# Output product: the samples' memory attention between the tiles of its second half, own buffers for the second weights, and the MLP's first slices amid the last norms

## The edit

The second half of `w_out` gets buffers `wo1H` and `wo1L` of its own, and is split while the first half is multiplied. The first tile's products wait for each slice of the merged rows in turn. The second half takes the samples' tile first, and steps of the samples' memory attention (transposed keys, queries, scores, values) stand between its later tiles on each engine; `hT` and the attention's buffers lie elsewhere, and the `cq` units make queries of the prompt alone. The first MLP weights are loaded and split after the `cq` units. Two of the three token ranges of the MLP's first unit are multiplied ahead of the transposes of the last two norms. The diff, cut to its core:

```diff
         return sum(t[2] for t in wtiles(s))
 
     order_mlp = [TT - 1] + list(range(TT - 1))
-    rows = ([("start", t) for t in range(TT)] + [("mem", t) for t in range(2)] + [("cross", t) for t in range(TT)]
+    rows = ([("start", t) for t in range(TT)] + [("mem", t) for t in range(2)] + [("cross", t) for t in order_mlp]
             + [("mlp", t) for t in order_mlp] + [("final", t) for t in range(TT)])
     row_at = {k: i for i, k in enumerate(rows)}
 
...
-        woH, woL, mgH, mgL = overlay(("woH", 64, KT, 512), ("woL", 4160, KT, 512), ("mgH", 19456, KT, TOK),
-                                     ("mgL", 28160, KT, TOK))
+        woH, woL, wo1H, wo1L, mgH, mgL = overlay(("woH", 64, KT, 512), ("woL", 4160, KT, 512), ("wo1H", 8704, KT, 512),
+                                                 ("wo1L", 12800, KT, 512), ("mgH", 19456, KT, TOK), ("mgL", 28160, KT, TOK))
+        wo_high, wo_low = (woH, wo1H), (woL, wo1L)
         hTH, hTL, wH, wL, hidH, hidL = overlay(("hTH", 4096, KT, TOK), ("hTL", 12800, KT, TOK), ("wH", 21504, 2, 2048),
                                                ("wL", 25600, 2, 2048), ("hidH", 29696, 2, 2, TOK), ("hidL", 34048, 2, 2, TOK))
-        hT = cut(PA, 8704, KT, TOK)
+        hT = cut(PA, 19456, KT, TOK)
...
         kmT = cut(PA, 31744, 2, MEM)
         vmr = cut(PA, 32256, 2, GW)
         qcT = cut(PA, 33792, 2, TOK)
-        qcb = cut(PA, 35968, 2, NB, 32)
-        kvx = cut(PA, 36480, 4, 2, GW)
+        qcb = cut(PA, 1088, 2, NB, 32)
+        qcs = cut(PA, 1600, 2, NEWK)
+        kvx = cut(PA, 6144, 4, 2, GW)
         ktx = cut(PA, 4096, 4, 2, GW)
         pX = cut(PA, 23552, 2, HPG, MEM)
         pTX = cut(PA, 27648, 2, 8, P)
-        PTx = cut(PA, 27648, 1, 512)
-        oX = cut(PA, 28160, GW)
-        pSx = cut(PA, 23552, MEM)
+        PTx = cut(PA, 64, 1, 512)
+        oX = cut(PA, 576, GW)
+        pSx = cut(PA, 832, MEM)
         oa2 = cut(PA, 38528, 3, 2, P)
...
+        def turned_at(i):
+
+            if k_chunks[i] < NWC:
+                return 512 * (4 + 2 * (i % 2)), 512
+            return 512 * (4 + i % 2), 256
+
+        def output_bank(j):
+
+            return (6, 7, 0, 1)[j % 4] if j < TT else (j - TT) % 2
 
...
                 output_weights(q)
-            sp.wait_ge(s_wod, 2 * TT)
-            sp.dma_start(kmT, key_rows.rearrange("c p m -> p c m")).then_inc(s_kml, 16)
-            sp.dma_start(vmr, p_memv[0, 0].rearrange("(t p) h d -> p t (h d)", p=P)).then_inc(s_kml, 16)
+            sp.wait_ge(s_wod, TT)
             for n in range(NWC, len(chunks)):
-                if n == NWC + 4:
-                    mlp_weights(0)
-                    mlp_weights(1)
-                    sp.dma_start(wco, cols(w_co, 0, D, 2)).then_inc(s_cow, 16)
                 _, hf, kv, _, bs = chunks[n]
                 if n >= NWC + 4:
                     chunk_free(sp, n - 4)
                 sp.dma_start(chunk_buf(n), (memk, memv)[kv][0, 4 * hf + bs[0]].rearrange("(p r) h d -> p r (h d)", r=2)
                              ).then_inc(s_kv[n % CB], 16)
-            for i in range(2, len(split_keys)):
+            sp.wait_ge(s_wod, 2 * TT)
+            sp.dma_start(kmT, key_rows.rearrange("c p m -> p c m")).then_inc(s_kml, 16)
+            sp.dma_start(vmr, p_memv[0, 0].rearrange("(t p) h d -> p t (h d)", p=P)).then_inc(s_kml, 16)
+            sp.dma_start(wco, cols(w_co, 0, D, 2)).then_inc(s_cow, 16)
+            sp.wait_ge(s_oe, len(sm))
+            for i in range(len(split_keys)):
                 mlp_weights(i)
             for t in range(TT):
                 sp.wait_ge(s_hn, row_at[("final", t)] + 1)
@@ -962,7 +977,7 @@
                     gp.dma_start(sg[:, i % 2, j, :], gate_rows[j, i]).then_inc(s_gl[i % 2], 16)
...
+            def memory_keys(u):
+                for i, c in enumerate(k_chunks):
+                    if chunks[c][0:2] == sm[u]:
+                        turn_chunk(i)
+
+            def memory_scores(u):
+                pe.wait_ge(s_qk, 3)
+                part_scores(u, 0)
+                pe.drain().then_inc(s_S, 1)
+
+            def memory_values(u):
+                quads_in(u)
+                if u > 2:
+                    pe.wait_ge(s_oe, u)
+                part_values(u, 0)
+                pe.drain().then_inc(s_o, 1)
+
+            def sample_queries():
+                pe.wait_ge(s_cqw, 16)
+                pe.wait_ge(s_he, row_at[("cross", TT - 1)] + 1)
+                for c in range(2):
+                    for k, w in enumerate(column_tile(wcq, KT, SLOTW, c)):
+                        at = SX + MEM + c * NEWK
+                        last = pe.matmul(psum[:, at:at + NEWK], w, hT[:, k, SEQ:TOK], start=(k == 0), stop=(k == KT - 1))
+                last.then_inc(s_csq, 1)
...
-            def output_tile(hf, t):
-                j = TT * hf + t
+            def output_tile(hf, p):
+                t = p if hf == 0 else order_mlp[p]
+                j = TT * hf + p
                 n = NEWK if t == TT - 1 else P
-                if j >= 4:
+                if hf:
+                    pe.wait_ge(s_xa, j - 1)
+                elif j >= 4:
                     pe.wait_ge(s_xa, j - 3)
+                out = psum[0:n, 512 * output_bank(j):512 * output_bank(j) + 512]
+                wh, wl = wo_high[hf], wo_low[hf]
                 for k in range(KT):
-                    if t == 0 and k % 2 == 0:
+                    if p == 0 and k % 2 == 0:
                         pe.wait_ge(s_ol, 4 * hf + k // 2 + 1)
+                    if j == 0:
+                        pe.wait_ge(s_ml, k + 1)
                     a, b = t * P, t * P + n
-                    pe.matmul(psum[0:n, 512 * (j % 4):512 * (j % 4) + 512], mgH[:, k, a:b], woH[:, k, :], start=(k == 0), stop=False)
-                    pe.matmul(psum[0:n, 512 * (j % 4):512 * (j % 4) + 512], mgH[:, k, a:b], woL[:, k, :], start=False, stop=False)
-                    last = pe.matmul(psum[0:n, 512 * (j % 4):512 * (j % 4) + 512], mgL[:, k, a:b], woH[:, k, :], start=False,
-                                     stop=(k == KT - 1))
+                    pe.matmul(out, mgH[:, k, a:b], wh[:, k, :], start=(k == 0), stop=False)
+                    pe.matmul(out, mgH[:, k, a:b], wl[:, k, :], start=False, stop=False)
+                    last = pe.matmul(out, mgL[:, k, a:b], wh[:, k, :], start=False, stop=(k == KT - 1))
                 last.then_inc(s_wod, 1)
 
             def output_projection():
-                pe.wait_ge(s_ml, KT)
-                for t in range(TT):
-                    output_tile(0, t)
-                for t in range(TT):
-                    output_tile(1, t)
-                    if t >= 1:
-                        turn_residual(t - 1)
-
-            def turn_residual(t):
-                if t >= 2:
-                    pe.wait_ge(s_he, row_at[("cross", t - 2)] + 1)
-                turn_row_tile(("cross", t), hn[:, t % 2, :], 2048 + 1024 * (t % 2))
+                for p in range(TT):
+                    output_tile(0, p)
+                for p in range(TT):
+                    output_tile(1, p)
+                    if p >= 1:
+                        turn_residual(p - 1)
+                    if p == 1:
+                        memory_keys(2)
+                    if p == 2:
+                        sample_queries()
+                    if p == 3:
+                        memory_scores(2)
+                        memory_keys(3)
+                    if p == 4:
+                        pe.wait_ge(s_ktv, len(k_chunks))
+                        turn_quads(2)
+                        memory_scores(3)
+                    if p == 5:
+                        memory_values(2)
+                        turn_quads(3)
+                    if p == 6:
+                        turn_output(2)
+                    if p == 7:
+                        memory_values(3)
+                    if p == 8:
+                        turn_output(3)
+
+            def turn_residual(p):
+                if p >= 1:
+                    pe.wait_ge(s_he, row_at[("cross", order_mlp[p - 1])] + 1)
+                turn_row_tile(("cross", order_mlp[p]), hn[:, p % 2, :], 1024)
 
             def residual_tokens(b):
-                if b == TOK:
+                if b == SEQ:
                     turn_residual(TT - 1)
-                pe.wait_ge(s_he, row_at[("cross", -(-b // P) - 1)] + 1)
+                pe.wait_ge(s_he, row_at[("cross", b // P - 1)] + 1)
 
...
+            def first_up_slice(x):
+
+                high, low = split_slot(("up", 0))
+                out, a, b = banks(unit_no[("up", 0, 0)], TOK)[x]
+                pe.wait_ge(s_hl2, 1 + min(-(-b // P), TT - 1))
+                for k, (wh, wl) in enumerate(zip(column_tile(high, KT, SLOTW, 0), column_tile(low, KT, SLOTW, 0))):
+                    pe.matmul(out, wh, hTH[:, k, a:b], start=(k == 0), stop=False)
+                    pe.matmul(out, wh, hTL[:, k, a:b], start=False, stop=False)
 ```

(172 more changed lines are left out.)

## The program it belongs to

```python
def cross_attend(h, mem_k, mem_v, w_cq, w_co):
    q = (h @ w_cq).reshape(b, t, MEM_HEADS, HEAD_DIM)            # 4 heads of 64
    s = jnp.einsum('bthd,bmhd->bhtm', q, mem_k).astype(jnp.float32) * HEAD_DIM ** -0.5
    p = jax.nn.softmax(s, axis=-1)
    o = jnp.einsum('bhtm,bmhd->bthd', p, mem_v)
    return o.reshape(b, t, MEM_WIDTH) @ w_co

def layer_tail(...):
    merged = jax.nn.sigmoid(g_a) * branch_a + jax.nn.sigmoid(g_b) * branch_b
    x = x + merged @ w_out                                       # the output product, 1024 x 1024
    x = x + cross_attend(rms_norm(x, norm_cross), mem_k, mem_v, w_cq, w_co)
    hid = jax.nn.relu(rms_norm(x, norm_mlp) @ w_up)              # D_FF = 4096
    return x + (hid * hid) @ w_down
```

## Where the time went without the edit

| what | value |
|---|---|
| time, median of 3 runs | 2247.32 us (2245.49 to 2252.7) |
| profiled execution | 2247.66 us, its span 2245.7 us, granted clock 0.975 |
| PE busy | 2094.5 us (93%) |
| PE weight loads busy | 1786.5 us (80%) |
| DVE busy | 914.8 us (41%) |
| ACT busy | 597.8 us (27%) |
| chain that ended last | PE 87%, DVE 5%, ACT 3%, DMA 2%, issue 2% |

### Its profile

How to read it: one execution, slowest core, us unless ns; L and a number is a source line. 1 busy time by engine, 2 the same in 40 slices (tenths; PEclk the granted TensorE clock), 3 DMA queues, 4 the chain that set the end, 5 groups by cost and what they waited for, 6 DMA issues and landing times.

```text
span 2245.7 us, 32378 instructions
## 1 busy us (share of the span) xinstructions
PE 2094.5 (93%) x13864; PEld 1786.5 (80%) x13864; DVE 914.8 (41%) x1148; ACT 597.8 (27%) x953; POOL 101.2 (5%) x180
## 2 busy tenths in 40 slices
PE   6999999999987679999999997799999999999998
PEld 6999999999964556666667754498889998889996
DVE  6112011111215747877552315534443434444436
ACT  5311111111141146666310324421111111111113
POOL 3120001001020000000000000000000000000000
PEclk9999999999999889999999997999999999999999
DMA  6777774212186347777533031011111111111102
GB/s 206 246 262 252 243 255 136 58 49 60 38 316 233 118 163 245 246 257 252 190 118 117 19 112 57 1 48 38 57 38 57 38 38 38 50 45 57 38 19 80
DMA packets 146128, 274.59 MB, mean 122 GB/s; under 512 B 10921, under 2 KB 83394, under 8 KB 145218
## 3 DMA queue, kind: packets, MB, share of 16 engines
q1 hardware_dynamic: 129874, 181.50, 24.7%
q10 hardware_dynamic: 2656, 46.80, 6.2%
q0 software_dynamic: 13456, 44.23, 5.8%
HBM read 244.72 MB, written 73.77 MB: 142 GB/s over the span
## 4 chain that ended last, share of the span: by engine, by line
PE 87%; DVE 5%; ACT 3%; DMA 2%; issue 2%; SPq 0%; PEldq 0%; ACTq 0%; PEld 0%; DVEq 0%
PE psum L1678 17%; PE psum L1011 13%; PE psum L1015 13%; PE psum L1013 13%; PE psum L992 5%; PE psum L1516 3%; PE psum L1468 2%; PE psum L1361 2%; PE psum L1434 1%; PE psum L1500 1%; PE psum L1362 1%; PE psum L1363 1%; PE psum L1572 1%; PE psum L1544 1%; PE psum L1061 1%
## 5 line engine op out<-in xcount | busy, mean ns | idle before, releaser
L1011 PE MATMUL psum<-h0H,w0H 128*128 128x368 f32 (+1 forms) x1080 | 239.6, 331 | 1.8 <-DVE w0L L2298 1.8
L1015 PE MATMUL psum<-h0H,w0L 128*128 128x368 f32 (+1 forms) x1080 | 238.0, 329 | 0.0
L1013 PE MATMUL psum<-h0L,w0H 128*128 128x368 f32 (+1 forms) x1080 | 237.6, 329 | 0.0
L2601 DVE TENSOR_TENSOR xt<-psum,xt 128x1024 f32<-128x1024 f32 x144 | 176.1, 1223 | 138.7 <-PE psum L1678 138.7
L1011 PEld LDWEIGHTS psum<-h0H,w0H 128*128 128x128 f32 x1080 | 185.1, 189 | 2.1 <-DVE w0L L2298 2.1
L1015 PEld LDWEIGHTS psum<-h0H,w0L 128*128 128x128 f32 x1080 | 186.4, 189 | 0.0
L1013 PEld LDWEIGHTS psum<-h0L,w0H 128*128 128x128 f32 x1080 | 186.1, 189 | 0.0
L1678 PE MATMUL psum<-wH,hidH 128*128 128x512 f32 (+1 forms) x576 | 177.9, 390 | 0.0
L1678 PE MATMUL psum<-wH,hidL 128*128 128x512 f32 (+1 forms) x576 | 177.8, 390 | 0.0
L1678 PE MATMUL psum<-wL,hidH 128*128 128x512 f32 (+1 forms) x576 | 177.4, 389 | 0.0
L2298 DVE TENSOR_TENSOR w0L<-RA,w0H 128x1024 fp32r<-128x1024 f32 x46 | 56.3, 1225 | 280.5 <-ACT w0H L1729 280.4
(11 more groups left out here) (300 smaller groups left out, 2875.0 us busy)
## 6 DMA issues: line engine op xcount, KB each, us to landing
RA<-in_cache_sb_k SPq DMA_DIRECT2D x128, 256.0 KB, 3.7
RA<-in_cache_sb_v SPq DMA_DIRECT2D x128, 256.0 KB, 4.0
RA<-in_w_in SPq DMA_DIRECT2D x46, 512.0 KB, 6.4
PA<-in_w_up SPq DMA_DIRECT2D x16, 1024.0 KB, 5.4
PA<-in_w_down SPq DMA_DIRECT2D x16, 1024.0 KB, 4.9
out<-in_cache_win_k ACTq DMA_DIRECT2D x8, 2040.0 KB, 9.4
out<-in_cache_win_v ACTq DMA_DIRECT2D x8, 2040.0 KB, 15.1
RA<-in_cache_win_k SPq DMA_DIRECT2D x26, 512.0 KB, 6.7
```

The lines of the kernel that those rows point to most:

```text
L1011: pe.matmul(out, wh, rhs_high[:, k, a:b], start=(k == 0), stop=False)
L1013: pe.matmul(out, wh, rhs_low[:, k, a:b], start=False, stop=False)
L1015: last = pe.matmul(out, wl, rhs_high[:, k, a:b], start=False, stop=(k == len(high) - 1))
L2601: nc.vector.tensor_tensor(xt[0:n, t, :], psum[0:n, at:at + 1024], xt[0:n, t, :], ALU.add).then_inc(s_ev, 1)
```

## On the chip

The kernel now needs 1.4% less time.

| | median | runs |
|---|---|---|
| before | 2249.65 us (2245.49 to 2252.7) | 4 |
| after | 2217.17 us (2215.59 to 2218.57) | 4 |

The ratio is 0.9857, with a 95% interval of 0.9836 to 0.9877: the changed kernel is 1.4% faster, 32.5 us by the medians. The profiled execution after has a span of 2214.7 us against 2245.7 us, 31.0 us less, and a granted clock of 0.984 against 0.975.

A forecast was written before the change was run, and what follows sets the result against it. TensorE (93% busy) was taken as the bound, with time coming only from its gaps and half-clock stretches. Terms of 15 + 6 + 12 = 33 us gave 2214 us, with stalls between tiles 2216 us, range 2207 to 2229.

The forecast's parts named there:

- Output product: Before and between the output product's halves: early first tile about 5 us, own buffers 8.3 us, with half-clock products about 15 us.
- Samples' attention: Between queries and prompt's first maximum: 24 us leave, an estimated 18 us come back between output tiles, net 6 us.
- MLP's first slices: At the last two norms: a first-unit token range fills each gap, 7.4 us plus about 4.5 us of clock, 12 us.
- The strongest way to the other side: Output tiles: VectorE and ScalarE delay each of eight by 4.4 us plus half clock; near 2266 us, chance of slower 0.02.

## Review

### Why the prediction was right, and which terms were off

The forecast was 2216 us, and the measured median is 2217.17. TensorE was the bound and time came from its gaps and half-clock stretches, as forecast. The main cause of the 32 us is that three serial waits around the output product, the samples' attention and the last norms now have TensorE's work beside them or are gone. They are worth 14, 5 to 9 and 8 us, each measured below.

- **Output product, forecast 15 us: the size held.** The product waited 5.2 us for the last low half of its rows and two times (2.5 and 2.9 us) for the second weights. With the second weights' own buffers and the early first tile alone, the kernel took 2234.0 us against 2248.31, 14.3 us less; the two halves took 45.8 and 54.8 us instead of 52.8 and 62.2. One reading was wrong on the way: the 8.3 us between the halves were taken for idle time, but twelve products ran in their midst and only 5.4 us were idle. The sum came out because the half clock behind the waits, products every 0.43 us instead of 0.23, was worth more than the forecast had left for it: about 4 us of the 14, not under 2.
- **Samples' attention, forecast 6 us net: the mechanism held.** As a serial chain it held 28.5 us between the queries and the prompt's first maximum; now 4.2 us stand there. Its steps between the tiles were estimated at 18 us, and with the attention left out altogether the kernel took 2199.33 us, 17.8 us less. Against the kernel that has all but this move the gain is 5 us by the stages of the traces and 8.9 us by the medians. The move gains because TensorE left a chain in which it was idle for 10.4 of 28.5 us and had a granted clock of 0.64, for a stretch in which it is idle for 3.6 of 73.2 us, at 0.98: its waits on the other engines are mostly covered by products of the next tile.
- **MLP's first slices, forecast 12 us: the term that was mis-sized.** These are the two of three token ranges of the MLP's first unit that now stand in the gaps of the last two norms. They are worth 8 us: adding them took the kernel from 2234.0 to 2226.06 us, and the stretch from the eighth residual product to the MLP's second unit from 30.6 to 22.4 us. The forecast counted both norm gaps as filled and the clock as kept. It missed that the first two token ranges had before covered the copy and the low half of the last normed rows. With them spent earlier, the third range waits 2.5 us for that low half, and its first products run at half clock. With another unit's middle range put into that wait, the wait was gone, the clock in the 9 us from there was 1.00 instead of 0.81, and the kernel from the first slice on took 788.5 us instead of 792.8. So the 4 us that were missing are this new wait and the clock behind it.
- **Luck in the total.** 2.5 us of the profiled difference lie ahead of the output product, where equal programs took from 1187.2 to 1192.1 us to the same point. The changed part gained 28.5 us, where the forecast had 33 less about 2 for stalls. The scatter made up for the difference. It is in the medians too: the forecast counted from 2247.32 us, and the kernel before had a median of 2249.65 us beside the changed one, so the gain is 30.2 us by the one and 32.5 us by the other.
- **The strongest way to the other side** was that ScalarE and VectorE, taking norms and attention steps in one order, would hold up each tile. It happened at two places only, in sum 2.7 us: the samples' first keys waited 1.9 us for ScalarE, which had a row's norm ahead of them. With two banks instead of four for the second half, no output product waited for VectorE's adds.

The view by work agrees with the views by stage: of the 31.0 us between the spans 19.3 are idle time, and 11.7 are less busy time with as many matmuls, at a mean granted clock of 0.984 instead of 0.975. The Trainium skill, "TensorE: Matmul & The Clock Gate", section "What's actually happening", says that TensorE is throttled to 1.2 GHz by default and activity releases it. The traces agree: the serial chain of the samples' attention had a granted clock of 0.64, and the stage that holds the same steps between dense products one of 0.98.

### What to carry to other kernels

A short serial chain over several engines costs TensorE both its waits and its clock. Split into steps between the tiles of a dense product it costs about its own work at full clock and what waits are left, here 18 us for 24 saved, so the net gain is much smaller than the chain. And when work is moved ahead into one gap, ask what it covered where it stood: the copies behind the last norm lost their cover here and took back 4 of 12 us.

### What the runs showed of the hardware

The same wait costs a half-clock stretch in one execution and none in another. In the changed kernel and in the one with the last wait filled, whose programs are equal up to there, TensorE waited 1.92 us before the last of the samples' first keys. In the first, the products after it were at half clock (0.43 us apart for seven of them, instead of 0.23), in the second at full clock, which made 1.6 us. The Trainium skill, "TensorE: Matmul & The Clock Gate", section "What's actually happening", says that the window of the clock gate runs freely and that the point of change depends on where the work falls in it; the two traces are in keeping with that, though they do not show the window. Likewise a wait of 2.71 us in the prompt's attention, ahead of its last but one residual product, was followed by full clock in the kernel before (eight transposes took 1.02 us) and by half clock in the changed one (1.90 us), in sum about 1.5 us. Terms of one or two us for the clock behind a short wait are therefore not to be had from a single trace.
